# Six weight units cast DRAM to DRAM by DMA instead of written back from SBUF, and one store of keys and values moved

## The diff under test

Units U_DN to U_DN + 5 are no longer written back from their slots. GpSimd issues a DMA for each that reads `wts` in float32 and writes `wtb` in bfloat16, two at the second, third and fourth residual store of tile 0's down projection, with two of them under way at most. Tile 1 to 7 take these units from `wtb`, as before. The store of tile 1's keys and values moves from tile 0's 19th up unit to the second of those residual stores.

```diff
--- before.py
+++ after.py
@@ -23,6 +23,7 @@
 AHEAD = 2
 NP = 3
 WB_AHEAD = 3
+CASTS_OUT = 2
 
 
 U_INB, U_INC, U_INA = 0, 2, 3
@@ -111,12 +112,20 @@
 
 def from_input(key):
 
-    return key[0] <= write_back_at(key[2])
+    return key[0] == 0 if from_copy(key[2]) else key[0] <= write_back_at(key[2])
+
+
+CAST_LATE = tuple(U_DN + u for u in range(6))
 
 
 def write_back_at(u):
 
     return 1 if U_UP <= u < U_DN and u not in WRITTEN_EARLY else 0
+
+
+def from_copy(u):
+
+    return u in CAST_LATE
 
 
 def size(j):
@@ -367,7 +376,7 @@
             before = left_by.get(key)
             if before is not None:
                 engine.wait_ge(*S.at(("used", before)))
-                if before[0] == write_back_at(before[2]):
+                if before[0] == write_back_at(before[2]) and not from_copy(before[2]):
                     engine.wait_ge(*S.at(("written", before[2])))
 
         def tensor_program(pe):
@@ -1338,7 +1347,18 @@
 
 
         def gpsimd_program(pool):
-            seen = [0]
+            seen, cast = [0], [0]
+
+            def cast_weights(n):
+
+                for k in range(cast[0], n):
+                    u = CAST_LATE[k]
+                    cols = UNIT_COLS.get(u, USZ)
+                    if k >= CASTS_OUT:
+                        pool.wait_ge(*S.at(("cast", CAST_LATE[k - CASTS_OUT])))
+                    pool.dma_start(out=wtb_d[u, :, 0:cols], in_=wts_d[u, :, 0:cols]).then_inc(
+                        *S.dma(f"weights_cast{k % CASTS_OUT}", ("cast", u)))
+                cast[0] = max(cast[0], n)
 
             def load_from_input(key):
 
@@ -1472,6 +1492,16 @@
                 pool.tensor_tensor(out=arena[:, jc * T:(jc + 1) * T], in0=cv[d][:, 0:T], in1=cv[4 + d][:, 0:T], op=ALU.mult).then_inc(
                     *S.up("pool_glu", ("glu", i, jc)))
 
+            def store_keys(j):
+                pool.wait_ge(*S.at(("kn", j, 7)))
+                pool.wait_ge(*S.at(("krope", j, 3)))
+                pool.dma_start(out=kvk_d[:, 0:96, j * T:(j + 1) * T].rearrange("h p t -> p h t"),
+                               in_=kcur[0:96, :].rearrange("p (h t) -> p h t", h=8)).then_inc(*S.dma("k_stored", ("kstored", j)))
+                pool.wait_ge(*S.at(("vn", j, 3)))
+                pool.wait_ge(*S.at(("one", 2)))
+                pool.dma_start(out=kvv_d[:, :, j * T:(j + 1) * T].rearrange("h p t -> p h t"),
+                               in_=vcur[:, :].rearrange("p (h t) -> p h t", h=8)).then_inc(*S.dma("v_stored", ("vstored", j)))
+
             def first_down(i):
 
                 for tok in ORDER[i]:
@@ -1485,16 +1515,9 @@
                             load_x(i + 2, tok[1] + 1)
                         elif tok[1] == 3 and i + 3 < NT:
                             load_x(i + 3, 0)
-
-            def store_keys(j):
-                pool.wait_ge(*S.at(("kn", j, 7)))
-                pool.wait_ge(*S.at(("krope", j, 3)))
-                pool.dma_start(out=kvk_d[:, 0:96, j * T:(j + 1) * T].rearrange("h p t -> p h t"),
-                               in_=kcur[0:96, :].rearrange("p (h t) -> p h t", h=8)).then_inc(*S.dma("k_stored", ("kstored", j)))
-                pool.wait_ge(*S.at(("vn", j, 3)))
-                pool.wait_ge(*S.at(("one", 2)))
-                pool.dma_start(out=kvv_d[:, :, j * T:(j + 1) * T].rearrange("h p t -> p h t"),
-                               in_=vcur[:, :].rearrange("p (h t) -> p h t", h=8)).then_inc(*S.dma("v_stored", ("vstored", j)))
+                        if tok[1] == 1:
+                            store_keys(i + 1)
+                        cast_weights(2 * tok[1])
 
             pool.dma_start(out=ident[:], in_=ident_d).then_inc(*S.dma("ident_in", ("landed", "ident")))
             pool.dma_start(out=cc[0][:, 0:512], in_=poolw_d).then_inc(*S.dma("poolw_in", ("landed", "poolw")))
@@ -1552,8 +1575,6 @@
                     if jc > 0:
                         product(i, jc - 1)
                     halo_columns(i, jc)
-                    if i == 0 and jc == 18 and NT > 2:
-                        store_keys(1)
                 if i < 2:
                     loads_up_to((i, "w", U_UP + NFC - 1))
                 product(i, NFC - 1)
@@ -1590,7 +1611,7 @@
                 u = key[2]
                 if u not in first_read:
                     first_read.append(u)
-                    sp.wait_ge(*S.at(("written", u)))
+                    sp.wait_ge(*S.at(("cast" if from_copy(u) else "written", u)))
                 slot_free(sp, key)
                 n = UNIT_COLS.get(u, USZ)
                 sl = wslot[key]
@@ -1599,7 +1620,7 @@
             def write_back(n):
 
                 for key in table[1]["w"][written[0]:n]:
-                    if key[0] == write_back_at(key[2]):
+                    if key[0] == write_back_at(key[2]) and not from_copy(key[2]):
                         u, sl = key[2], wslot[key]
                         cols = UNIT_COLS.get(u, USZ)
                         sp.wait_ge(*S.at(("landed", key)))
```

## The computation

```python
D_MODEL = 1024; BATCH = 8; SEQ = 4096; D_FF = 2816; N_HEADS = 8; N_META = 16; CHUNK = 64

def token_mixer(u, ...):
    z = u @ w_in
    v_pool, c_q, c_kv, k_rope, g_logit = jnp.split(z, SPLIT_POINTS, axis=-1)
    y_pool = multiscale_pool(v_pool, pool_w, pool_scale) @ p_pool
    y_mla = mla_attention(c_q, c_kv, k_rope, ...) @ p_mla      # block-causal over all earlier tokens
    g = jax.nn.sigmoid(g_logit + b_gate).reshape(B, L, 2, D_MODEL)
    return (g[:, :, 0] * y_pool + g[:, :, 1] * y_mla) @ w_out

def conv_ffn(h, w_up, conv_w, conv_b, w_down):
    a = h @ w_up
    c = causal_conv3(a, conv_w) + conv_b
    gate, up = jnp.split(c, 2, axis=-1)
    return (jax.nn.silu(gate) * up) @ w_down

h = layer_norm(concat(meta, x))
h = layer_norm(ALPHA * h + token_mixer(h))
h = layer_norm(ALPHA * h + conv_ffn(h))
```

## Baseline

| what | value |
|---|---|
| time, median of 3 runs | 2335.01 us (2328.92 to 2710.48) |
| time of the profiled execution | 2332.15 us |
| span of its slowest core | 2330.6 us (cores 2299.1 to 2330.6) |
| TensorE (PE) busy | 2162.9 us, 93% |
| VectorE, ScalarE, GpSimd busy | 70%, 57%, 27% |
| chain of waits, by engine | PE 78%, DMA 10%, DVE 5%, issue 3% |
| chain, loads of weights | from wtb 4%, from wts 3%; write-backs 1% |

### Its profile

The page is one execution under the profiler, slowest core; times in us unless marked ns, Lnnn a source line. Parts: engine busy times, 40 slices in busy tenths (PEclk is TensorE's granted clock), DMA queues, the critical chain, the costliest instruction groups (busy, mean ns, idle before and its releaser), DMA issues.

```text
span 2330.6 us, 39316 instructions; the slowest of 8 cores (2299.1 to 2330.6 us)
## 1 busy us (share of the span) xinstructions
PE 2162.9 (93%) x10926; PEld 994.2 (43%) x10926; DVE 1626.8 (70%) x2110; ACT 1319.5 (57%) x2019; POOL 632.9 (27%) x950
## 2 busy tenths in 40 slices
PE   4589977888999999999999999999999999999796
PEld 2234433343444444444444444444444444444342
DVE  7657865666887878678757977478763797335785
ACT  3533735236652677347772678726788257994250
POOL 3112651134402541134201541025400154001141
PEclk9799989999999999999999999999999999999898
DMA  9787896859766445744557446574464744435442
GB/s 222 171 185 185 163 207 168 238 132 232 207 191 231 142 166 159 229 172 155 170 160 240 147 152 197 150 241 140 165 182 116 241 141 141 115 106 184 151 152 93
DMA packets 132925, 404.46 MB, mean 174 GB/s; under 512 B 15676, under 2 KB 22972, under 8 KB 132684
## 3 DMA queue, kind: packets, MB, share of 16 engines
q1 hardware_dynamic: 98288, 283.69, 39.1%
q0 software_dynamic: 30944, 111.23, 19.7%
q10 hardware_dynamic: 3488, 7.04, 1.1%
HBM read 366.30 MB, written 73.92 MB: 189 GB/s over the span
## 4 chain that ended last, share of the span: by engine, by line
PE 78%; DMA 10%; DVE 5%; issue 3%; POOL 1%; ACT 1%; DVEq 0%; ACTq 0%; SPq 0%; POOLq 0%
PE ps L668 24%; PE ps L399 19%; PE ps L569 9%; PE ps L590 9%; PE ps L688 9%; PE ps L641 5%; DMA sb_wslot<-wtb 4%; DMA sb_wslot<-wts 3%; DMA wtb<-sb_wslot 1%; PE ps L411 1%; DVE sb_cn L1163 1%; DMA res<-sb_xr 1%; DVE sb_htm L1011 1%; PE ps L501 1%; ACT sb_pt L853 0%
## 5 line engine op out<-in xcount | busy, mean ns | idle before, releaser
L853 ACT ACTIVATE sb_pt<-ps 128x1024 bf16<-128x1024 f32 x576 | 573.7, 1000 | 175.8 <-PE ps L569 161.6
L668 PE MATMUL ps<-sb_hTh,sb_wslot 128*128 128x512 bf16 x2816 | 632.6, 380 | 12.2 <-DMA sb_wslot<-wts 8.5
L688 PE MATMUL ps<-sb_wslot,sb_arena 128*128 128x512 bf16 x1408 | 466.5, 382 | 25.5 <-DMA sb_wslot<-wts 23.1
L668 PEld LDWEIGHTS ps<-sb_hTh,sb_wslot 128*128 128x128 bf16 x2816 | 274.1, 98 | 345.5 <-issue 23.0
L399 PE MATMUL ps<-sb_hTx,sb_wslot 128*128 128x512 bf16 (+1 forms) x1664 | 388.9, 382 | 6.4 <-DMA sb_wslot<-wtb 5.5
L1236 DVE SCALAR_TENSOR_TENSOR sb_cc<-ps,sb_consts,sb_cc 128x511 f32<-128x511 f32 x352 | 263.0, 747 | 93.0 <-ACT sb_cc L894 77.1
L894 ACT ACTIVATE sb_cc<-ps,sb_consts 128x512 f32<-128x512 f32 x352 | 273.2, 777 | 70.0 <-PE ps L668 62.9
L1472 POOL TENSOR_TENSOR sb_arena<-sb_cc 128x512 bf16<-128x512 f32 x176 | 227.0, 1290 | 305.2 <-ACT sb_cc L902 305.2
L569 PE MATMUL ps<-sb_qa,sb_kslot 96*128 96x512 bf16 x896 | 298.8, 381 | 4.6 <-ACT sb_pt L853 4.1
L590 PE MATMUL ps<-sb_pt,sb_kslot 128*128 128x512 bf16 x896 | 293.6, 378 | 0.0
L1239 DVE SCALAR_TENSOR_TENSOR sb_cc<-ps,sb_consts,sb_cc 128x510 f32<-128x510 f32 x352 | 263.3, 748 | 36.6
(11 more groups left out here) (166 smaller groups left out, 2344.1 us busy)
## 6 DMA issues: line engine op xcount, KB each, us to landing
sb_wslot<-wtb SPq DMA_DIRECT2D x362, 512.0 KB, 4.2
sb_wslot<-wts POOLq DMA_DIRECT2D x70, 512.0 KB, 10.2
wtb<-sb_wslot SPq DMA_DIRECT2D x54, 512.0 KB, 9.0
sb_kslot<-kvv SPq DMA_DIRECT2D x96, 256.0 KB, 4.8
sb_kslot<-kvk SPq DMA_DIRECT2D x96, 192.0 KB, 3.6
out<-sb_htm POOLq DMA_DIRECT2D x32, 512.0 KB, 5.3
res<-sb_xr POOLq DMA_DIRECT2D x28, 512.0 KB, 4.9
sb_htm<-res POOLq DMA_DIRECT2D x28, 512.0 KB, 7.3
```

What stands on the lines that cost most here:

```text
L668: ins = pe.matmul(ps[b][:, :], lhsT=wu[:, kc * 256 + br * 128:kc * 256 + (br + 1) * 128], rhs=hTh[:, kc * T:(kc + 1) * T], start=kc == 0, ...
L688: ins = pe.matmul(ps[b][:, :], lhsT=arena[:, kc * T + s * 128:kc * T + (s + 1) * 128], rhs=wd[kc // 4][:, (kc % 4) * 512:(kc % 4 + 1) * 51 ...
L853: act.activation(out=pt[k % NP][:, 0:W], in_=ps2[1 + k % 2][:, 0:W], func=AF.Exp, scale=ATTN_SCALE).then_inc(*S.up("act_exped", ("p", j, k)))
```

## Expected

It took the DMA engines to set the pace where the change acts. The fourth unit of the second half landing some 5 us sooner, less 2 us for four casts, gave about 3 us faster: 2332 us, range 2315 to 2347.

## Measured

Change in run time: +0.57%.

With the change the kernel took 2353.49 us (median), against 2336.64 us before; the ratio is 1.0057, 95% interval 1.0036 to 1.0078, about 13 us slower. These medians are over all 21 executions of each kernel, seven of the new one and two of the old in the chip's slower state, and the ratio compares the others, whose medians are 2349.56 and 2335.64 us. The forecast was 2332 us, 2315 to 2347. The slowdown is clear of noise, but far under 2%.

A forecast was written before the change was run, and what follows sets the result against it.

The forecast's parts named there:

- the DMA engines set the pace from 319 to 373 us: In the stage where the change acts: DMA share 1.03, TensorE busy 30.8 of 54 us, the rest four waits for weights.
- the wait of 11.8 us for the third down unit: First of TensorE's four waits, its load issued right behind tile 1's keys and values; the change was to remove it.
- the waits for write-backs: GpSimd's 11.93 us for a write-back, ahead of issuing the load of the second half's fourth unit; to be taken away.
- most of it would come back at the tenth down unit: Most of the first wait returns at the last; keys, values and two casts precede this load, landing some 5 us sooner.
- Two casts in front of that load at 7 us: Issued at the second residual store, ahead of the fourth unit's load: 3 to 4 us each, 7 us for two.
- The saving by the six write-backs at 12 us: Six write-backs leave the saturated stretch, about 2 us of DMA each (0.5 MB at 239 GB/s), 12 us in all.
- The other four casts at 2 us: From 373 to 416 us, DMA share 0.53, partly beside loads for tile 1's mixer: they may cost 2 us.
- The sum: For the whole change: minus 5 plus 2, about 3 us faster, 2332 us, no change by 2%.
- The way to the other side that was named: Casts take twice as long as loads, holding the second half's last three units and the mixer's loads: 15 us more, 2350.

## Review

### Why the prediction was wrong: four casts priced at 2 us cost 8.4, and two priced at 7 cost 10.6

The main cause: the six DRAM-to-DRAM casts stand in the way of loads that TensorE waits for, in two places. With them left out (the write-backs too, as in the change, and other weights used by tiles 1 to 7) tile 0's down projection and tile 1's mixer took 178.5 us; with them, 197.5 us, where the kernel before takes 186.5 us. With the same six casts, but the first two and the store of keys and values issued behind the loads, and the last two some 50 to 60 us later, they took 184.0 us and the kernel took 0.9986 of the time before (0.9950 to 1.0022), against 1.0057 for the change (1.0036 to 1.0078). So 13.5 of the 19.0 us that the casts cost were the cost of their places, and this is more than the 11.0 us by which the two stages grew. These stage times are means over the eight cores of one profiled execution each.

- That the DMA engines set the pace from 319 to 373 us, and that the wait of 11.8 us for the third down unit and the waits for write-backs would go: right. TensorE was busy 18.65 us from 319 to 340 us where it had been 9.21 us.
- That most of it would come back at the tenth down unit (the fourth of the second half), behind keys, values and two casts: right in kind, too small in size. Its load was to land some 5 us sooner than before. It ended the wait at 373.88 us, before at 373.21 us; issued at 344.96 us, it took 28.8 us in the chain of waits. The longest wait tells what stood in front of it, in the mean of the cores: 24.3 us with the store and the casts, 13.8 us with the casts left out, 14.8 us with the casts kept and the store at its old place.
- Two casts in front of that load at 7 us: this step failed. The longest wait was 10.5 us longer with them than with the casts left out, and the down projection 10.6 us longer.
- The saving by the six write-backs at 12 us: this was overestimated. Without casts the two stages took 8.0 us less than before, and moving the store alone had changed them by 0.9 us, so the write-backs gave 7 to 8 us. It counts on full DMA engines, where fewer bytes mean an earlier landing. But with the store moved and the write-backs gone they were less full: the DMA share from 319 to 340 us, in the mean of the cores, was 0.89, before 1.03, and the store and the casts then came all at once at 342 us. The share stayed at 1.03 with the store moved alone and at 1.02 with the store at its old place and the casts kept, so the lull takes both. It did not make the loss: with the casts left out it was there too (0.90), and the stages were shorter than before. Whether it is why 12 us were only 8 no run shows.
- The other four casts at 2 us, since the DMA share from 373 to 416 us was only 0.53: this is the step that missed most. The mixer took 98.7 us with the casts and 90.2 us without, a difference of 8.4 us (from the unrounded means). The share was a mean over a stretch whose end was full, as the slowest core before shows (the two numbers at the end of each line are the DMA share and GB/s):

```profile
385.00:400.00 15.00, 14.48 (x74) 6.94 (x75) 13.71 (x19) 11.56 (x13) 2.12 (x4) 1.00 0.35 110
410.00:420.00 10.00, 9.14 (x47) 4.18 (x46) 7.48 (x8) 5.80 (x7) 0.00 (x0) 1.00 0.95 240
```

- The last two casts were issued at 409.28 us, just where the share was 0.95. Issued 50 to 60 us later they left the mixer's waits at 4.4 us, which is that of before, instead of 10.3 us, and the mixer was 5.5 us shorter. The other 2.9 of the 8.4 us no run splits up.
- The sum was minus 12, plus 7, plus 2; it measured minus 8.0, plus 10.6, plus 8.4, that is plus 11.0 us against a forecast of minus 3.
- The way to the other side that was named (casts that hold the last three down units and the mixer's loads, 15 us, 2350 us) is what took place, at 11 us in the stages and 13 us in the time, and the range, to 2347 us, left it out. Its condition was another one, though: a cast was to take twice as long as a load. Two casts issued at 386.56 us, beside light traffic, landed in 9.4 us, and the loads from the input in 9.6 us (median of 70), so the place was enough without it.

The write-backs were issued by SyncE on the hardware queue, the casts go by GpSimd on the software one. The page's queue rows show the move: q1 fell from 283.69 to 280.80 MB and q0 rose from 111.23 to 114.11 MB. The Trainium skill, "DMA: Bandwidth & Descriptors", section "SWDGE vs HWDGE vs iDMA", says that a cast during a DMA can only be done on GpSimd's software path and that just one such queue is allocated. The trace agrees as far as it goes: the casts are on q0, with the loads from the input, and values, casts and the loads issued behind them landed in the order of their issue, 21.5, 25.6 and 29.7 us (medians) after it.

### What to carry to other kernels

A transfer taken off one queue and put on another is priced by what stands behind it there and beside it, not only by its bytes: ask which load is issued next on that queue, and who waits for it. Here the same six casts cost 19.0 us in one set of places and 5.5 us in another. And judge a slot for background transfers by stretches of 10 us, not by the mean over the stage: here 0.53 hid 0.35 and 0.95.

### What the runs showed that was not expected

- The length of the waits overstates what is won by removing them. With the store and two casts behind the loads the waits for the input fell by 16.0 us (25.8 to 9.8) but the down projection by only 8.3 us. Of the difference 5.2 us, in the mean of the cores, are new waits for past keys, which the change hardly had (0.1 us).
- A move that mended one of the two places hardly moved the time of the slowest core: 1.0055 with the store and two casts behind the loads, 1.0038 with the last two casts later, against 1.0057. Only with both did the time fall, by 0.7%.
- In the long wait the granted clock went from 1.00 (319 to 340 us) to 0.50, the lower level of 1.2 GHz (360 to 373 us, no matmul), and the down projection's matmuls behind it took 0.54 to 0.63 us, until at 380.61 us they took 0.38 us again. Before did the same at the same place (0.58 us at 373.21 us), with 0.38 us again from 378.00 us; from 373 to 385 us the granted clock was 0.81 before and 0.70 after. So a small part of the difference may lie here, and no run tells it apart.
